# One-hot comparisons of a mixture-of-experts layer: the row of slot numbers in bf16 instead of fp32

## The diff under test

The tile `e_slots`, written twice by copies at the start of the expert stage and read by every one-hot comparison, is kept in bf16 instead of fp32. Its values are whole numbers from 0 to 159. The comparison's output was bf16 before, and its per-partition scalar `e_place` stays fp32.

```diff
-        slots = M.sb("e_slots", [P, 2 * P])
+        slots = M.sb("e_slots", [P, 2 * P], BF16)
         onehot = M.sb("e_onehot", [P, NT, 2 * P], BF16)
```

## The computation

```python
logits = (xt @ router_w + router_b).astype(jnp.float32)
top_val, top_idx = lax.top_k(logits, TOP_K)              # TOP_K = 4 of 32
gate = jax.nn.softmax(top_val, axis=-1)
...
def expert_block(args):
    tok, e, g = args
    hcat = xt[tok] @ w1[e] + b1[e]
    a = jnp.minimum(hcat[:, :D_FF], SWIGLU_LIMIT)
    up = jnp.clip(hcat[:, D_FF:], -SWIGLU_LIMIT, SWIGLU_LIMIT)
    glu = a * jax.nn.sigmoid(SWIGLU_ALPHA * a)
    return (((up + 1.0) * glu) @ w2[e] + b2[e]) * g[:, None]
...
out = jax.ops.segment_sum(y.reshape(n_rows, D), row_tok, num_segments=N)
```

## Baseline

| | |
|---|---|
| time, median of 3 runs | 2618.44 us (2617.91 to 2625.34) |
| profiled execution: its own time | 2609.31 us |
| profiled execution: span | 2607.6 us |
| TensorE matmul busy | 2313.7 us (89%) |
| TensorE weight load busy | 1596.0 us (61%) |
| VectorE busy | 1892.5 us (73%) |
| ScalarE busy | 1398.8 us (54%) |
| GpSimd busy | 377.4 us (14%) |
| one-hot comparisons in the page's groups of the expert stage, 128x256 | 272, 89.9 us busy |

### Profiler output for the unedited kernel

One profiled execution on the slowest core, in us unless ns is written; L12 is line 12 of the kernel. 1 busy time (PEld: TensorE's weight loads), 2 busy tenths in 40 slices (PEclk: granted clock), 3 DMA queues, 4 the chain that ended last, 5 costly groups with the idle time before them and its releaser, 6 DMA issues. The chain is left out here.

```text
span 2607.6 us, 40117 instructions
## 1 busy us (share of the span) xinstructions
PE 2313.7 (89%) x12627; PEld 1596.0 (61%) x12694; DVE 1892.5 (73%) x3313; ACT 1398.8 (54%) x1758; POOL 377.4 (14%) x266
## 2 busy tenths in 40 slices
PE   6996888899898963999999999999999999999993
PEld 4665555455455851577666666667677666666662
DVE  3334666677676457789988778889899987778883
ACT  3231444455555111567766556667767665556663
POOL 3110000000001214012211211212121211111210
PEclk9998999899899975999999999999999999999996
DMA  3001000000001541689887877879889877877874
GB/s 133 24 16 39 6 10 0 17 1 1 2 1 68 177 150 53 241 296 354 319 310 277 291 279 282 329 295 339 317 289 353 318 278 255 279 282 291 322 286 158
DMA packets 107745, 504.39 MB, mean 193 GB/s; under 512 B 11363, under 2 KB 19230, under 8 KB 73790
## 3 DMA queue, kind: packets, MB, share of 16 engines
q1 hardware_dynamic: 88766, 449.16, 44.9%
q0 software_dynamic: 16032, 43.92, 7.0%
q10 hardware_dynamic: 2880, 10.49, 1.0%
HBM read 467.22 MB, written 36.31 MB: 193 GB/s over the span
## 5 line engine op out<-in xcount | busy, mean ns | idle before, releaser
L1940 DVE TENSOR_TENSOR e_lo<-raw,e_hi 128x2048 fp32r<-128x2048 f32 x396 | 903.4, 2288 | 215.2 <-ACT e_hi L1861 214.3
L1861 ACT CAST e_hi<-raw 128x2048 fp32r<-128x2048 f32 x396 | 753.7, 1907 | 287.9 <-PE e_pU L1738 136.5
L1731 PE MATMUL e_pU<-e_hi,e_xhi 128*128 128x512 f32 x1056 | 314.8, 420 | 1.6 <-issue 1.6
L1731 PE MATMUL e_pU<-e_hi,e_xlo 128*128 128x512 f32 x1056 | 288.3, 395 | 0.0
L1738 PE MATMUL e_pU<-e_lo,e_xhi 128*128 128x512 f32 x1056 | 287.0, 394 | 0.0
L1731 PEld LDWEIGHTS e_pU<-e_hi,e_xhi 128*128 128x128 f32 x1056 | 186.2, 191 | 115.3 <-issue 66.1
L1731 PEld LDWEIGHTS e_pU<-e_hi,e_xlo 128*128 128x128 f32 x1056 | 201.5, 191 | 45.8
L1738 PEld LDWEIGHTS e_pU<-e_lo,e_xhi 128*128 128x128 f32 x1056 | 199.9, 189 | 44.3
L1656 POOL DMA_INDIRECT acc<-e_y,e_idx x33 | 62.5, 1893 | 932.5 <-ACT e_y L1884 932.5
L847 PE MATMUL n_pS<-n_k,n_q 96*128 96x512 f32 (+3 forms) x384 | 151.6, 501 | 25.3 <-ACT n_q L1162 14.0
L1731 PE MATMUL e_pD<-e_hi,e_hhi 128*128 128x512 f32 x528 | 159.0, 423 | 1.5 <-DVE e_hlo L1946 1.5
(11 more groups left out here) (372 smaller groups left out, 3685.6 us busy)
## 6 DMA issues: line engine op xcount, KB each, us to landing
raw<-in_moe_w SPq DMA_DIRECT2D x396, 1024.0 KB, 7.7
x_t<-in_x SPq DMA_DIRECT2D x8, 512.0 KB, 3.3
raw<-in_w_out SPq DMA_DIRECT2D x8, 512.0 KB, 6.1
r_x<-in_x SPq DMA_DIRECT2D x8, 512.0 KB, 4.6
acc<-r_h ACTq DMA_DIRECT2D x8, 512.0 KB, 5.3
hn<-r_hn ACTq DMA_DIRECT2D x8, 512.0 KB, 4.4
f_h<-acc SPq DMA_DIRECT2D x8, 512.0 KB, 8.0
out<-f_o SPq DMA_DIRECT2D x8, 512.0 KB, 4.1
```

The source lines that it names most:

```text
L1731: last = T.matmul(bank(out, b), a[:, k, :], hi[sl][:, c0 + 512 * b:c0 + 512 * b + 512], start=first and a is a_hi and (k, c0) == steps[0], ...
L1861: nc.scalar.copy(hi[sl][:], raw[r][:]).then_inc(hi_ready, 1)
L1940: V.tensor_tensor(lo[sl][:], raw[r][:], hi[sl][:].bitcast(F32), ALU.subtract).then_inc(lo_ready, 1)
```

## Expected

TensorE was taken to set the pace in the expert items, with VectorE ending some of its waits. Savings of 6.5, 1 and 0.5 us sum to 8 us: 2618.4 to about 2610.5, predicted as 2611 us, range 2601 to 2621.

## Timing with the edit

The kernel needs nearly the same time, 0.32% less.

| | before | after |
|---|---|---|
| median, 8 runs each | 2618.74 us (2610.5 to 2625.34) | 2610.42 us (2603.61 to 2612.06) |
| profiled execution: its own time | 2609.31 us | 2611.51 us |
| profiled execution: span | 2607.6 us | 2609.7 us |
| VectorE busy | 1892.5 us | 1870.1 us |
| TensorE matmul busy | 2313.7 us | 2319.4 us |

The ratio is 0.9968, with a 95% interval of 0.9953 to 0.9982: 8.3 us less, and by the interval 4.7 to 12.3 us less. The profiled execution of the kernel before, 2609.31 us, was faster than all of its eight timed runs (2610.5 at the lowest), that of after one of its slower ones, so the two spans say nothing of the gain. What can be compared is the inside of the traces.

What follows compares the result with a forecast made beforehand.

Steps and rivals of the forecast that it cites:

- the forecast sum: Expert items: 6.5 us less waiting for e_hlo, 1 us for e_u, 0.5 us on the first item's comparisons, 8 us in all.
- The rate: One-hot comparisons over 256 columns on VectorE: bf16 input halves the column part of about 134 ns, 348 to 281 ns.
- the fp32 scalar operand: Rival at the comparisons: it or the comparison itself keeps the old rate, time stays 2618 us; within 0.3% had 0.47.
- The VectorE time: One-hot comparisons on VectorE: 280 of them lose 18.8 us, 0.27 us per group of four; most goes into idle time.
- The waits for the subtraction e_hlo: TensorE's 24 waits for e_hlo, 38.6 us in all, each shrink by 0.27 us, 6.5 us together.
- The step that failed: TensorE's 16 waits for e_u, 12.5 us in all and partly set by ScalarE and loads, shrink by 1 us.
- the prediction's own way to a slower time: Rival: raw buffers freed sooner, loads bunch, ScalarE's 105.3 us of load waits grow a tenth; 2621 to 2629 us; slower 0.11.
- The start: The first item's comparisons, ahead of the loop: 0.5 us gained.

## Review

### Why the prediction was right, and where it was off

The main cause of the gain: eight short comparisons per expert item got cheaper, and four of them stand on VectorE right ahead of a subtraction (its result is e_hlo) that frees PSUM for TensorE's next turn of the hidden rows. That group went from 1.06 to 0.79 us, TensorE's typical wait behind it from 0.56 to 0.29 us, and all such waits from 38.6 to 33.0 us. With the comparisons moved behind that subtraction, fp32 took 2594.5 us and bf16 2596.8, so their rate then makes no measurable difference; with only the first group moved, in fp32, the kernel took 2596.6 us. With the bf16 row and every other tile at its old address it took 2610.2, so the layout of memory has no part. The gain is the shorter first group.

The time. The prediction was 2611 us, 2601 to 2621; the median is 2610.42 us, 8.3 us below the 2618.74 of before, where the forecast sum was 8 us. It had put 0.42 on faster by over 0.3% and 0.47 on within 0.3%; the measured 0.32% lies at that border, and its interval, 0.18% to 0.47%, on both sides of it. That 8 met 8.3 is in part luck: the waits of which the sum was made gave 4.5 us, 5 with the start, and the rest goes with TensorE's clock, which the sum put at nothing.

The rate. It forecast 348 ns to go to 281 ns, from the 67 ns by which 256 columns cost more than 128. Measured: 281 ns, with starts 0.20 us apart, not 0.26. That the fp32 form was already fast showed in the columns: 67 ns for 128 more is 0.52 ns each, where two instructions of the same kind (VectorE's tensor_scalar, clipping fp32 values that they read from PSUM) took 417 ns for 256 columns and 1214 for 1024, 1.04 ns each. By the Trainium skill (VectorE: DVE Perf Modes, "Mode 2×_2P — use both read ports for one tensor") an instruction with one tensor operand, read from and written to SBUF, gives two results a cycle even in fp32; the two slopes agree. By the same page of the Trainium skill ("What auto-detection actually checks") the two-port and the 16-bit mode combine where there is a single source, it and the destination lie in SBUF, and every tensor is 16-bit; the 67 ns saved agree with a column part halved, and the fp32 scalar operand didn't stand in the way.

The VectorE time. It expected 280 comparisons to lose 18.8 us; the 272 from 1000 us on lost 21.1 us (89.9 to 68.8). What is more than forecast goes with GpSimd: beside its indirect transfers 24 comparisons took 509 to 541 ns in fp32, and 17 took 336 to 397 ns in bf16. Most of the 21.1 us is not on the path: VectorE's idle time ahead of its largest work, the low parts of the weights, grew from 214.3 to 235.0 us.

The waits for the subtraction e_hlo. Forecast: 24 times 0.27 us, 6.5 us. Measured: 5.6 us less, 0.27 in each typical item; of the nine waits of 2.5 us and more, the last did not change and others gave 0.15 to 0.7 us.

The step that failed: another wait was to shrink by 1 us, that of TensorE for VectorE to clip the up projection (e_u) out of PSUM, and it grew, from 12.5 to 13.6 us. Along with it ScalarE's waits for loads grew from 105.3 to 113.5 us, and VectorE's waits for ScalarE by 20.7 us; which of these made it grow is not shown. In the kernel with both groups moved the same waits for e_u are 17.2 us, those for the subtraction of the tokens' rows grew from 41.9 to 48.2, and those of ScalarE for loads are 126.5; so there half of the 22.1 us gained at e_hlo is given back at the next hand-overs. The growth of the waits for loads is the prediction's own way to a slower time, which had them grow by a tenth; they grew by 8%, and of that 2.5 us show on TensorE's weight-load side and nothing in the waits of its matmuls, so it did not cost the gain.

The start. It gave 0.5 us for the comparisons ahead of the loop. The first eight took 1.66 us, not 2.19, and TensorE's one wait for them fell from 15.1 to 14.6 us; the next eight, beside GpSimd's work on the biases, took 9.94 us, not 10.53. In this pair of traces neither can be seen at the loop: the kernel after was 2.49 us behind at the first comparison, 1.36 behind after the second eight, and 3.86 behind at the first pass of the loop.

The rest of the size goes with TensorE's clock. Less waiting for e_hlo (5.6) and more for e_u (1.1) make 4.5 us, just under the measured 4.7 to 12.3 us and short of 8.3. The clock changes between its two levels, 2.4 and 1.2 GHz, within every execution, and its mean differs from one execution to the next. The 30 executions of the kernel before that ran beside the experiments stand here against 20 with the bf16 row (the kernel after, and the one that keeps the old addresses), grouped by that mean; at 0.952 and 0.951, where 9 of the 30 lie, there is none of the 20:

| mean granted clock | before, median | bf16 row, median | difference |
|---|---|---|---|
| 0.953 | 2617.5 us (3) | 2613.4 us (3) | 4.1 us |
| 0.954 | 2617.2 us (10) | 2613.4 us (4) | 3.8 us |
| 0.955 | 2615.2 us (5) | 2610.9 us (5) | 4.4 us |
| 0.956 | 2614.5 us (2) | 2608.3 us (5) | 6.2 us |
| 0.957 | 2609.2 us (1) | 2603.8 us (3) | 5.4 us |

At the same clock the gain is 4 to 6 us, about what the waits explain; this is an estimate from groups of 1 to 10. The rest of the 8.3 us comes with a slightly higher clock: the median of the 30 is 0.954, that of the 20 is 0.955. The clock alone doesn't fix a time, as eight executions of the kernel before at 0.952 took 2613.2 to 2627.2 us. With every comparison issued twice the same shows in large: of the 36.4 us by which the traced loop in fp32 was longer than in bf16, 21.6 were waits and 14.7 the same matmuls at a lower clock. What stays open is whether less waiting raises the clock: the four executions with the first group moved all had 0.957, the four of the doubled fp32 kernel 0.949 to 0.952, but none held the clock and changed the waits, so this is argued and not shown.

### What to carry to other kernels

A narrow type on a small constant tile pays only where its reader stands ahead of something another engine waits for; look there before counting an engine's busy time. Where such work is in the way and nobody needs it soon, moving it is worth more than making it cheaper: the shorter comparisons gave 8 us here, issuing the fp32 ones one step later (behind that subtraction and the next low part) gave 23. And read the cost of an instruction from the distance between starts (0.26 us), not from its duration (0.35 us), when several follow each other.

### What the runs showed of the hardware that was not expected

A comparison of 256 columns takes 281 ns in bf16. By the estimate from the two widths (128 more columns of fp32 cost 67 ns) some 214 ns of that are fixed, so halving the column part saves only 67 ns of 348.

At one place the bf16 form doesn't escape GpSimd. At the start of the stage, with GpSimd's subtraction on the biases in progress (1002.95 to 1008.94 us in the trace before), one comparison took 6150 ns; in the kernel after, the longest took 6081 ns, at the same place in the program. The change of type left that wait as it was. Beside GpSimd's indirect transfers in the loop both forms were held now and then, the bf16 form for less: 24 comparisons took 509 to 541 ns in fp32, against a median of 348, and 17 took 336 to 397 ns in bf16, against 281. Many others beside such transfers took no longer than usual; what tells them apart is not shown.

Taking work out of one hand-over gives part of the waiting to others. With both groups of fp32 comparisons moved, TensorE waited 22.1 us less for e_hlo, but 4.7 us more for e_u and 6.3 us more for the tokens' rows. In the two kernels with the comparisons moved, ScalarE's waits for loads became 52 and 48 in number, 126.5 and 116.5 us, where the kernel before had 32 and 105.3 us.
